# The second half of W_rs split and placed behind the conv units, state work merged over real and imaginary parts

## The chip, the cores and the metric

One Trainium2 chip, all 8 cores. Each core computes 128 of the 1024 positions and runs the same program on its own slice of `x`; the cores exchange nothing. The metric is device time in microseconds (us) of the slowest core. The profile is of one execution and shows the slowest core, here core 1.

## What is computed

One decoder layer in float32, cut to its shape (d = 1024, sequence 1024):

```
h = RMSNorm(x); [u | g | xc | Bc | Cc | gc | rs | rc] = h @ W_in
y = S5_scan(u)  # 32 groups x 16 channels, 64 complex states per group: s_t = a s_(t-1) + B u_t, y = Re(C s) + D u
y = GELU(y); y = y * sigmoid(y @ W_glu + b); y_a = (y * SiLU(g)) @ W_ssm_out
z = Bc * causal_dwconv3(Cc * xc) * SiLU(gc);  y_b = z @ W_conv_out
m = sigmoid(rs) * y_a + sigmoid(rc) * y_b;    x = x + RMSNorm(m @ W_o)
x = x + RMSNorm((p @ W_ple) * sigmoid(x @ W_gate))
```

## The kernel before

Weights come in units of 128 x 1024 floats (0.5 MB). SyncE loads them in the order of `unit_list` into 14 `raw` buffers; a buffer is loaded again when its unit is used up. A unit is worked on in one of two ways. Native: TensorE (PE) multiplies in float32 straight from `raw`; this is so for `gc`, `gs`, `bc`, `xc`, `cc`, `glu` ("channel units", line L1330, 128 or 130 columns) and for `rc` half 1 and both halves of `rs` (`native_rows`, L1342, 512 columns, each matmul two instructions). Split: ScalarE (ACT) copies the unit to a high part rounded to fp32r (`hi_upto`, L503), VectorE (DVE) subtracts to get the low part (`lo_piece`, L725), and PE multiplies three times, high by high, low by high, high by low (`three`, L1302 to L1304); this is so for `wu`, `x`, `rc` half 0 (`EARLY_SPLIT`) and the tail `co`, `so`, `wo`, `ple`, `gate`. High and low parts of the tail go round a ring of nine pairs.

Every engine's order is written out by hand. PE: `u` blocks, `gc`, transposes and the products that give the state of the earlier blocks, `gs`, scan inputs 0 and 1, `rc`, `rs`, `bc`, then `xc` and `cc` pair by pair, `glu`, and the tail: `co` half 0 (needs the conv result `cv` in high and low parts, signal `cv_ready`), `so` half 0 (needs `y2` in both parts, `y2_ready`), `co` and `so` half 1, `wo` and so on. In between stand `outputs(c)` (L1440), which turn the states of `states(c)` into outputs, and `scan_inputs` (L1427). `BANKS` says which of 8 PSUM banks each product takes; `opened` makes PE wait until the previous user of the bank has been read.

VectorE's order: `combine` (a tree over the seven earlier blocks, 2 halves x 3 levels x 8 operations), `first_state`, then `states(0)` to `states(3)`: rotate the inputs by `turn_r`, `turn_i` (4 products, 2 sums), scan each of 4 pairs with its decay for the real and for the imaginary part (8 scans of 128 at L1060), rotate back (4 products, 2 sums of 512). Between them stand `y_in` and `y_out` (GELU, its sigmoid on ScalarE) and `gate_product(half)` (`bc` times SiLU(`gc`), read from the banks of `bc`). Then come, mixed by hand, `conv_product` (`cc` times `xc`), `conv_taps` (behind ScalarE's `last_tap`), `conv_lo`, the low parts of `co` half 0, `so` half 0 and `co` half 1 up to unit 2 (nine), and then `y2` and its low part `y_lo` (L1186, L1188). `link` and `after` wait for VectorE's own earlier instruction. ScalarE runs sigmoids, `xc_copy`, `last_tap`, `conv_hi` and the high parts (`hi_tail`).

## Time and profile before

| | |
|---|---|
| median of 2 runs | 218.31 us (218.02 to 218.59) |
| the profiled execution | 218.56 us; span of its slowest core 216.8 us |
| spans of the cores | 215.6 to 216.8 us |
| VectorE, ScalarE, GpSimd busy | 191.0, 95.2, 1.8 us |
| granted TensorE clock, mean of a core | 0.988 to 0.995 |
| DMA | 58.63 MB, mean 270 GB/s |

The span runs from the first to the last instruction of a core; the device time has some 1.8 us around it. In the rows, "busy" is the time in which an engine executes, a releaser behind "<-" is what ended an idle stretch. Matmuls of one group overlap, so their rate is read from start to start.

### The profile page before, as it was taken

Reading aid. Unit: us, or ns where it says so; the run is one execution under the profiler, and the core shown is the slowest. Engines: PE = TensorE matmul, PEld = TensorE weight load, DVE = VectorE, ACT = ScalarE, POOL = GpSimd, SP = SyncE. Lnnn points to the kernel's source line nnn. Section 1 sums busy time; section 2 is a strip of 40 time slices with the busy share of each in tenths; the row PEclk is TensorE's granted clock in tenths of the full one; section 3 lists DMA queues with packets and bytes.
Section 4 is the critical chain, followed back from the end, with each engine's and each line's share of the span. In section 5 each row is a group of like instructions: output and inputs, shape, how many; then the busy total and the mean of one; then the engine's idle time right before and its main releaser. Section 6 shows DMA issues by size and latency. Waiting matters only on the chain.

```text
span 216.8 us, 3824 instructions; the slowest of 8 cores (215.6 to 216.8 us)
## 1 busy us (share of the span) xinstructions
PE 206.4 (95%) x1434; PEld 176.0 (81%) x1434; DVE 191.0 (88%) x467; ACT 95.2 (44%) x158; POOL 1.8 (1%) x8
## 2 busy tenths in 40 slices
PE   8799999999999999999999999999999899999970
PEld 8688888888999999744459999999997788886860
DVE  0578989999998799999999999986998999988964
ACT  2548577900849913101101000025686944868440
POOL 1000000010000000000000000000000000000000
PEclk9999999999999999999999999999999999999997
DMA  5998999999999879998996789999999999992002
GB/s 101 327 308 227 310 322 328 330 353 321 357 321 283 284 199 263 316 308 296 298 339 218 246 260 290 280 290 279 279 308 264 336 326 358 341 356 98 0 0 97
DMA packets 16866, 58.63 MB, mean 270 GB/s; under 512 B 1872, under 2 KB 2256, under 8 KB 16848
## 3 DMA queue, kind: packets, MB, share of 16 engines
q1 hardware_dynamic: 16704, 58.13, 83.6%
q10 hardware_dynamic: 144, 0.26, 0.5%
q8 instruction: 11, 0.18, 0.3%
q14 instruction: 7, 0.06, 0.1%
HBM read 57.86 MB, written 0.52 MB: 269 GB/s over the span
## 4 chain that ended last, share of the span: by engine, by line
PE 76%; DVE 14%; ACT 3%; DMA 3%; issue 2%; DVEq 0%; ACTq 0%
PE banks L1330 23%; PE banks L1342 10%; PE banks L1302 9%; PE banks L1304 9%; PE banks L1303 9%; DVE ring_lo L725 8%; PE banks L1369 3%; PE banks L1375 3%; PE banks L1372 3%; DMA first_tile<-in_first_in 3%; PE banks L1417 3%; DVE cv L731 2%; PE banks L1401 2%; PE banks L1440 1%; PE banks L1427 1%
## 5 line engine op out<-in xcount | busy, mean ns | idle before, releaser
L1330 PEld LDWEIGHTS banks<-hx,raw 128*128 128x128 f32 x576 | 65.1, 191 | 1.3 <-issue 1.1
L1330 PE MATMUL banks<-hx,raw 128*128 128x128 f32 (+1 forms) x576 | 65.9, 275 | 0.0
L725 DVE TENSOR_TENSOR ring_lo<-raw,ring_hi 128x1024 fp32r<-128x1024 f32 (+1 forms) x44 | 48.8, 1136 | 4.9 <-ACT ring_hi L503 4.4
L503 ACT ACTIVATE ring_hi<-raw 128x1024 fp32r<-128x1024 f32 (+1 forms) x44 | 41.3, 982 | 3.3 <-DMA raw<-in_x_blocks 1.9
L1342 PE MATMUL banks<-raw,hx 128*128 128x512 f32 x48 | 21.0, 594 | 0.0
L1342 PEld LDWEIGHTS banks<-raw,hx 128*128 128x128 f32 x48 | 9.0, 190 | 10.7 <-issue 10.5
L1302 PE MATMUL banks<-wu_hi,ring_hi 128*128 128x512 f32 x32 | 12.6, 392 | 0.0
L1304 PE MATMUL banks<-wu_hi,ring_lo 128*128 128x512 f32 x32 | 12.5, 390 | 0.0
L1303 PE MATMUL banks<-wu_lo,ring_hi 128*128 128x512 f32 x32 | 12.5, 389 | 0.0
L1060 DVE TENSOR_TENSOR_SCAN rot<-small,rot 128x128 f32<-128x128 f32 x32 | 12.4, 465 | 0.0
L559 ACT ACTIVATE gelu_part<-gelu_part 128x128 f32<-128x128 f32 x4 | 1.2, 310 | 23.4 <-DVE gelu_part L1116 23.4
L512 ACT ACTIVATE rows_x<-rows_x 128x1024 f32<-128x1024 f32 x8 | 8.5, 1058 | 3.7 <-DMA rows_x<-in_x_rows 3.7
L1369 PE MATMUL banks<-wu_hi,ring_hi 128*128 128x512 f32 x32 | 8.6, 392 | 1.2 <-ACT wu_hi L487 1.2
L522 ACT ACTIVATE u_prior<-banks,rstd_u 128x512 f32<-128x512 f32 x7 | 4.3, 693 | 11.4 <-DVEq L925 11.4
L1299 PE MATMUL banks<-ones 128*128 128x128 f32 x48 | 8.1, 344 | 1.0 <-POOL ones L460 1.0
L1302 PE MATMUL banks<-ring_hi,xt_hi 128*128 128x256 f32 (+1 forms) x24 | 8.1, 338 | 0.7 <-issue 0.4
L1299 PEld LDWEIGHTS banks<-ones 128*128 128x128 f32 x48 | 7.9, 257 | 1.1 <-POOL ones L460 1.0
L1372 PE MATMUL banks<-wu_hi,ring_lo 128*128 128x512 f32 x32 | 8.6, 389 | 0.0
L1375 PE MATMUL banks<-wu_lo,ring_hi 128*128 128x512 f32 x32 | 8.6, 389 | 0.0
L1369 PEld LDWEIGHTS banks<-wu_hi,ring_hi 128*128 128x128 f32 x32 | 5.9, 188 | 2.5 <-issue 1.3
L1304 PE MATMUL banks<-ring_hi,xt_lo 128*128 128x256 f32 (+1 forms) x24 | 7.7, 320 | 0.0
L1303 PE MATMUL banks<-ring_lo,xt_hi 128*128 128x256 f32 (+1 forms) x24 | 7.6, 319 | 0.0
(202 smaller groups left out, 379.1 us busy)
## 6 DMA issues: line engine op xcount, KB each, us to landing
raw<-in_w_units SPq DMA_DIRECT2D x87, 512.0 KB, 6.8
rows_x<-in_x_rows SPq DMA_DIRECT2D x8, 512.0 KB, 13.5
raw<-in_x_blocks SPq DMA_DIRECT2D x4, 512.0 KB, 11.0
raw<-in_x_slabs SPq DMA_DIRECT2D x3, 512.0 KB, 10.9
...
```

The lines of the kernel that those rows point to most:

```text
L503: S.activation(hi[:, cols], raw_piece(piece), ACT.Copy).then_inc(hi_done, 1)
L725: return V.tensor_tensor(o, a, b, op)
L1060: last = V.tensor_tensor_scan(dst[:, a, :], t("mag")[:, pair].to_broadcast([P, NT]), src[:, a, :], first[:, pair], ALU.mult, ALU.add)
L1299: M.matmul(o[:, 0:P], ones[:], ones[:], start=True, stop=True)
L1302: M.matmul(o, s_hi, m_hi, start=first, stop=False)
L1303: M.matmul(o, s_hi, m_lo, start=False, stop=False)
L1304: return M.matmul(o, s_lo, m_hi, start=False, stop=last)
L1330: last = M.matmul(o[:, cols], w[:, at_k:at_k + P], moving(k), start=(k == 0), stop=(k == k_count - 1))
L1342: last = M.matmul(o, own(k), slot(u)[:, half_cols(j)], start=(k == 0), stop=(k == KD - 1))
L1369: M.matmul(o[b], x_hi[:, b, :], wu_hi[:, k, :], start=(k == 0), stop=False)
L1372: M.matmul(o[b], x_lo[:, b, :], wu_hi[:, k, :], start=False, stop=False)
L1375: last = M.matmul(o[b], x_hi[:, b, :], wu_lo[:, k, :], start=False, stop=(k == KD - 1))
```

## The change

The second half of `rs` is no longer native. Its four units (`LATE_SPLIT`) get high and low parts in buffers of their own and move, on PE and in the load order, from ahead of `bc` to behind the last `cc` unit. `outputs(0)` and `scan_inputs(2)`, `(3)` move behind the second `bc` unit, `outputs(1)` behind the seventh, `outputs(2)` behind `xc` pair 1, `outputs(3)` behind `cc` pair 2. Banks are dealt out anew: `bc` takes 0 and 1, `cc` pair 0 takes 0, `xc` pairs 1 and 2 take 1, `rs` half 1 takes 7.

On VectorE, `combine`, `first_state` and `states` work on real and imaginary parts in one instruction, and one scan of 1024 elements replaces eight. It reads its decay from a table that is 0 at the start of each of the 8 segments (zeroed by GpSimd) and the pair's magnitude elsewhere, which ScalarE writes anew for each `states(c)` (`decay_of`); the start value is added to the first column of each segment. `combine` goes from 48 instructions to 15: per level two products and one sum over all 32 planes, and two sums over 16; `hx_hi` moves behind the early high parts and `hx_lo` behind the first level. `gate_product(0)` and `(1)` move behind `states(1)` and `(2)`.

```diff
-    for name in ("rc", "rs"):
-        units += natural(name, 0, D) + natural(name, 1, D)
+    units += natural("rc", 0, D) + natural("rc", 1, D) + natural("rs", 0, D)
     units += channels("bc", KD)
     for pair in range(KD // 2):
         units += [(name, 2 * pair + i) for name in ("xc", "cc") for i in range(2)]
-    units += channels("glu", KS // 2)
+    units += natural("rs", 1, D) + channels("glu", KS // 2)
     for half in range(2):
         units += natural("co", half, D) + natural("so", half, SSM_W)
...
 EARLY_SPLIT = natural("rc", 0, D)
+LATE_SPLIT = natural("rs", 1, D)
 
 
 def job_of(u):
...
-    BANKS += [(("rs", 0), (2,)), (("y", 0), (3,)), (("bu", 1), (4, 5, 6, 7)), (("rs", 1), (0,)), (("bc", 0), (1,))]
-    BANKS += [(("bc", 1), (2,)), (("xc", 0), (0,)), (("cc", 0), (4,)), (("xc", 1), (5,)), (("cc", 1), (6,))]
-    BANKS += [(("xc", 2), (7,)), (("cc", 2), (0,)), (("xc", 3), (1,)), (("cc", 3), (2,)), (("glu", 0), (3,))]
+    BANKS += [(("rs", 0), (2,)), (("y", 0), (3,)), (("bc", 0), (0,)), (("bu", 1), (4, 5, 6, 7)), (("bc", 1), (1,))]
+    BANKS += [(("xc", 0), (2,)), (("cc", 0), (0,)), (("xc", 1), (1,)), (("cc", 1), (2,)), (("xc", 2), (1,))]
+    BANKS += [(("cc", 2), (4,)), (("xc", 3), (5,)), (("cc", 3), (6,)), (("rs", 1), (7,)), (("glu", 0), (3,))]
     BANKS += [(("co", 0), (4,)), (("so", 0), (5,)), (("co", 1), (6,)), (("m_t", 0), (3,)), (("so", 1), (7,))]
     BANKS += [(("wo", 0), (0,)), (("wo", 1), (1,)), (("m_t", 1), (4,)), (("ple", 0), (2,)), (("ple", 1), (3,))]
...
+            def decay_of(c):
+
+
+                act.wait_ge(q_ready, 1)
+                if c:
+                    act.wait_ge(scan_done, c)
+                S.activation(decay[:, :, :, 1:NT],
+                             mag[:, 4 * c:4 * c + 4].unsqueeze(1).unsqueeze(3).to_broadcast([P, 2, 4, NT - 1]),
+                             ACT.Copy).then_inc(decay_ready, 1)
...
-            act.wait_ge(hx_ready, 1)
-            wait_used(act, ("x", NPRIOR))
-            S.activation(hx_hi[:], hx[:, :, HALO:TX], ACT.Copy).then_inc(hx_hi_done, 1)
...
+            act.wait_ge(hx_ready, 1)
+            S.activation(hx_hi[:], hx[:, :, HALO:TX], ACT.Copy).then_inc(hx_hi_done, 1)
...
+            decay_of(0)
             sigmoid_gate("rc", 0)
+            decay_of(1)
             sigmoid_gate("rc", 1)
             sigmoid_gate("rs", 0)
-            sigmoid_gate("rs", 1)
+            decay_of(2)
             gelu(0)
-            gelu(1)
+            decay_of(3)
             def xc_copy(pair):
                 job = ("xc", pair)
...
             xc_copy(0)
+            gelu(1)
+            xc_copy(1)
+            hi_tail("rs", 1, 0)
             gelu(2)
-            xc_copy(1)
+            last_tap(0)
+            last_tap(1)
+            hi_tail("rs", 1, 1)
+            conv_hi(0)
+            xc_copy(2)
+            hi_tail("rs", 1, 2)
+            conv_hi(1)
+            last_tap(2)
+            hi_tail("rs", 1, 3)
             gelu(3)
-            last_tap(0)
-            conv_hi(0)
-            last_tap(1)
-            conv_hi(1)
             hi_tail("co", 0, 0)
-            xc_copy(2)
-            hi_tail("co", 0, 2)
-            last_tap(2)
-            hi_tail("co", 0, 3)
             conv_hi(2)
             xc_copy(3)
+            hi_tail("co", 0, 2)
+            last_tap(3)
+            hi_tail("co", 0, 3)
+            conv_hi(3)
             hi_tail("co", 1, 0)
-            last_tap(3)
-            hi_tail("co", 1, 1)
-            conv_hi(3)
+            sigmoid_gate("rs", 1)
             hi_tail("co", 1, 2)
...
             def states(c):
 
                 q = slice(4 * c, 4 * c + 4)
-                tr, ti = turn_r[:, q, :], turn_i[:, q, :]
-                r0, r1, r2, r3, r4, r5 = (w[:] for w in rot)
-                w_r, w_i = (rotated_inputs(c, ri) for ri in range(2))
+                tr, ti = (w[:, q, :].unsqueeze(1).to_broadcast([P, 2, 4, NT]) for w in (turn_r, turn_i))
+                x, y, r = (w[:] for w in rot)
+                w = both_inputs(c)
 
                 wait_side(dve, ("in", c | 1))
-                V.tensor_tensor(r0, tr, w_r, ALU.mult)
-                m1 = mark(tt(r1, ti, w_i, ALU.mult))
-                V.tensor_tensor(r2, tr, w_i, ALU.mult)
-                V.tensor_tensor(r3, ti, w_r, ALU.mult).then_inc(bu_read, 1)
+                m1 = mark(tt(x, w, tr, ALU.mult))
+                V.tensor_tensor(y, w, ti, ALU.mult).then_inc(bu_read, 1)
                 after(m1)
-                m1 = mark(tt(r0, r0, r1, ALU.add))
                 dve.wait_ge(bu_read, c + 1)
-                m2 = mark(tt(r2, r2, r3, ALU.subtract))
-
-                def scan(dst, src, first):
-                    for a in range(4):
-                        pair = slice(4 * c + a, 4 * c + a + 1)
-                        last = V.tensor_tensor_scan(dst[:, a, :], t("mag")[:, pair].to_broadcast([P, NT]),
-                                                    src[:, a, :], first[:, pair], ALU.mult, ALU.add)
-                    return mark(last)
-
-                after(m1)
-                m1 = scan(r4, r0, t("qr"))
-                after(m2)
-                m2 = scan(r5, r2, t("qi"))
-                after(m1)
-                V.tensor_tensor(r0, tr, r4, ALU.mult)
-                V.tensor_tensor(r3, ti, r4, ALU.mult)
-                after(m2)
-                m1 = mark(tt(r1, ti, r5, ALU.mult))
-                m2 = mark(tt(r2, tr, r5, ALU.mult))
+                V.tensor_tensor(x[:, 0], x[:, 0], y[:, 1], ALU.add)
+                link(tt(x[:, 1], x[:, 1], y[:, 0], ALU.subtract))
+                dve.wait_ge(q_ready, 1)
+                link(tt(x[:, :, :, 0], x[:, :, :, 0], twice("q")[:, :, q], ALU.add))
+                dve.wait_ge(decay_zeroed, 1)
+                dve.wait_ge(decay_ready, c + 1)
+                V.tensor_tensor_scan(r.rearrange("p r i t -> p (r i t)"), decay[:].rearrange("p r i t -> p (r i t)"),
+                                     x.rearrange("p r i t -> p (r i t)"), 0.0, ALU.mult, ALU.add).then_inc(scan_done, 1)
+                dve.wait_ge(scan_done, c + 1)
+                m1 = mark(tt(x, r, tr, ALU.mult))
+                m2 = mark(tt(y, r, ti, ALU.mult))
                 if c >= 2:
 
                     wait_side(dve, ("out", c - 2))
                 after(m1)
-                V.tensor_tensor(s_r[c % 2][:], r0, r1, ALU.subtract)
                 after(m2)
-                V.tensor_tensor(s_i[c % 2][:], r2, r3, ALU.add).then_inc(state_ready, 1)
+                V.tensor_tensor(s_r[c % 2][:], x[:, 0], y[:, 1], ALU.subtract)
+                V.tensor_tensor(s_i[c % 2][:], x[:, 1], y[:, 0], ALU.add).then_inc(state_ready, 1)
 
                 dve.wait_ge(state_ready, c + 1)
 
...
+            c_blocks()
+            lo_tail(*EARLY_SPLIT[2])
+            lo_tail(*EARLY_SPLIT[3])
+            dve.wait_ge(v_ready, G // 4)
+            combine("a1", slice(0, 6, 2), slice(1, 6, 2))
             dve.wait_ge(hx_hi_done, 1)
             V.tensor_tensor(hx_lo[:], hx[:, :, HALO:TX], hx_hi[:].bitcast(f32), ALU.subtract).then_inc(hx_split, 1)
-            c_blocks()
-            lo_tail(*EARLY_SPLIT[2])
-            for half in range(2):
-                if half == 1:
-                    lo_tail(*EARLY_SPLIT[3])
-                pairs = slice(PAIRS // 2 * half, PAIRS // 2 * (half + 1))
-                dve.wait_ge(v_ready, G // 8 * (half + 1))
-                for _ in combine(t("a1r"), t("a1i"), slice(0, 6, 2), slice(1, 6, 2), pairs):
-                    pass
-                for _ in combine(t("a2r"), t("a2i"), slice(0, 7, 4), slice(2, 7, 4), pairs):
-                    pass
-                for _ in combine(t("a4r"), t("a4i"), slice(0, 1), slice(4, 5), pairs):
-                    pass
+            combine("a2", slice(0, 7, 4), slice(2, 7, 4))
+            combine("a4", slice(0, 1), slice(4, 5))
             dve.wait_ge(b_raw_loaded, 16)
-            after(first_state())
+            first_state()
 
             dve.wait_ge(u_f_ready, 1)
             states(0)
             states(1)
             y_in(0)
+            gate_product(0)
             states(2)
             y_in(1)
             y_out(0)
+            gate_product(1)
             states(3)
             y_out(1)
             y_in(2)
-            gate_product(0)
             y_out(2)
-            y_in(3)
-            y_out(3)
-            gate_product(1)
-            dve.wait_ge(y1_ready, KS)
-            dve.wait_ge(sgs_ready, 1)
             def conv_lo(pair):
                 k = slice(2 * pair, 2 * pair + 2)
                 dve.wait_ge(cv_hi_done, pair + 1)
                 V.tensor_tensor(cv_lo[:, k], cv[:, k], cv_hi[:, k].bitcast(f32), ALU.subtract).then_inc(cv_ready, 1)
 
             conv_product(0)
-            link(tt(sgs[:], y1[:], sgs[:], ALU.mult))
+            lo_tail("rs", 1, 0)
+            conv_product(1)
             conv_taps(0)
-            conv_product(1)
+            lo_tail("rs", 1, 1)
             conv_lo(0)
             conv_taps(1)
+            lo_tail("rs", 1, 2)
+            conv_lo(1)
+            conv_product(2)
+            lo_tail("rs", 1, 3)
+            y_in(3)
+            conv_taps(2)
+            y_out(3)
             lo_tail("co", 0, 0)
-            conv_lo(1)
+            dve.wait_ge(y1_ready, KS)
+            dve.wait_ge(sgs_ready, 1)
+            link(tt(sgs[:], y1[:], sgs[:], ALU.mult))
+            conv_lo(2)
             lo_tail("co", 0, 1)
-            conv_product(2)
+            conv_product(3)
             lo_tail("co", 0, 2)
-            conv_taps(2)
+            conv_taps(3)
             lo_tail("co", 0, 3)
-            conv_lo(2)
-            lo_tail("so", 0, 1)
-            conv_product(3)
-            lo_tail("co", 1, 0)
-            conv_taps(3)
-            lo_tail("co", 1, 1)
             conv_lo(3)
             lo_tail("co", 1, 2)
             dve.wait_ge(glu_sig, 1)
...
             for u in EARLY_SPLIT:
                 natural_unit(u, o, hx_hi, hx_lo, KD)
             native_rows("rc", (1,), {})
-            native_rows("rs", (0, 1), {(1, 2): first_outputs})
-            channel_units("bc", 0, KD, {2: lambda: outputs(1)})
+            native_rows("rs", (0,), {})
+            channel_units("bc", 0, KD, {1: first_outputs, 6: lambda: outputs(1)})
             for pair in range(KD // 2):
                 for name in ("xc", "cc"):
                     for i in range(2):
                         channel_unit((name, 2 * pair + i), own_and_halo, KD, TX)
-                    if (name, pair) == ("xc", 0):
+                    if (name, pair) == ("xc", 1):
                         outputs(2)
-                    if (name, pair) == ("xc", 1):
+                    if (name, pair) == ("cc", 2):
                         outputs(3)
+            o = opened(("rs", 1))
+            for u in LATE_SPLIT:
+                natural_unit(u, o, hx_hi, hx_lo, KD)
             pe.wait_ge(y1_ready, KS)
             for i in range(KS // 2):
                 channel_unit(("glu", i), lambda k: y1[:, k, :], KS)
```

On VectorE, `states` before (`rot` are its work buffers, `banks` the PSUM input, `small` the decays and start values):

```order
L1048 TENSOR_TENSOR rot_92<-turn_r,banks 128x512
L725 TENSOR_TENSOR rot_93<-turn_i,banks 128x512
L1050 TENSOR_TENSOR rot_94<-turn_r,banks 128x512
L1051 TENSOR_TENSOR rot_95<-turn_i,banks 128x512
L725 TENSOR_TENSOR rot_92<-rot_92,rot_93 128x512
L725 TENSOR_TENSOR rot_94<-rot_94,rot_95 128x512
L1060 SCALAR_TENSOR_TENSOR rot_96<-small,rot_92 128x128 x4
L1060 SCALAR_TENSOR_TENSOR rot_97<-small,rot_94 128x128 x4
L1069 TENSOR_TENSOR rot_92<-turn_r,rot_96 128x512
L1070 TENSOR_TENSOR rot_95<-turn_i,rot_96 128x512
L725 TENSOR_TENSOR rot_93<-turn_i,rot_97 128x512
L725 TENSOR_TENSOR rot_94<-turn_r,rot_97 128x512
```

and now, from `states(2)`:

```order
L768 TENSOR_TENSOR rot_98<-banks,turn_r 128x1024
L1094 TENSOR_TENSOR rot_99<-banks,turn_i 128x1024
L1097 TENSOR_TENSOR rot_98<-rot_98,rot_99 128x512
L768 TENSOR_TENSOR rot_98<-rot_98,rot_99 128x512
L768 TENSOR_TENSOR rot_98<-rot_98,small 128x8
L1103 SCALAR_TENSOR_TENSOR rot_100<-decay,rot_98 128x1024
L768 TENSOR_TENSOR rot_98<-rot_100,turn_r 128x1024
L768 TENSOR_TENSOR rot_99<-rot_100,turn_i 128x1024
L1113 TENSOR_TENSOR s_r_102<-rot_98,rot_99 128x512
L1114 TENSOR_TENSOR s_i_104<-rot_98,rot_99 128x512
```

Products and sums cover both parts at once, a sum over 8 elements is new, and the eight scans (printed here as SCALAR_TENSOR_TENSOR) are one.

On VectorE behind the last gate product, before (`xcs` is the conv product, `cv` the taps' result, `ring_lo` a low part):

```order
L969 TENSOR_TENSOR sg<-banks,sg 128x512
L1090 TENSOR_TENSOR xcs<-banks,xcs 128x260
L725 TENSOR_TENSOR sgs<-y_146,sgs 128x512
L731 SCALAR_TENSOR_TENSOR cv<-xcs,first_tile,cv 128x128 x4
L1106 TENSOR_TENSOR cv<-cv,sg 128x256
L1090 TENSOR_TENSOR xcs<-banks,xcs 128x260
L1162 TENSOR_TENSOR cv_lo<-cv,cv_hi 128x256
L731 SCALAR_TENSOR_TENSOR cv<-xcs,first_tile,cv 128x128 x4
L1106 TENSOR_TENSOR cv<-cv,sg 128x256
L725 TENSOR_TENSOR ring_lo_72<-raw_59,ring_hi_63 128x1024
L1162 TENSOR_TENSOR cv_lo<-cv,cv_hi 128x256
L725 TENSOR_TENSOR ring_lo_73<-raw_60,ring_hi_64 128x1024
```

and now, from the last `y_out` ahead of the conv work:

```order
L1156 TENSOR_TENSOR y_150<-y_150,gelu_part 128x128
L1124 TENSOR_TENSOR xcs<-banks,xcs 128x260
L768 TENSOR_TENSOR late_lo_89<-raw_53,late_hi_85 128x1024
L1124 TENSOR_TENSOR xcs<-banks,xcs 128x260
L774 SCALAR_TENSOR_TENSOR cv<-xcs,first_tile,cv 128x128 x4
L1140 TENSOR_TENSOR cv<-cv,sg 128x256
L768 TENSOR_TENSOR late_lo_90<-raw_54,late_hi_86 128x1024
L1186 TENSOR_TENSOR cv_lo<-cv,cv_hi 128x256
L774 SCALAR_TENSOR_TENSOR cv<-xcs,first_tile,cv 128x128 x4
L1140 TENSOR_TENSOR cv<-cv,sg 128x256
L768 TENSOR_TENSOR late_lo_91<-raw_55,late_hi_87 128x1024
L1186 TENSOR_TENSOR cv_lo<-cv,cv_hi 128x256
```

Four subtractions into `late_lo` have come in between the conv steps, the product into `sgs` has moved further down.

On PE, the last native unit of `rs` with the first of `bc`, and the last `cc` units with what follows, before:

```order
L1342 MATMUL banks<-raw_60,hx 128x512 x2
L1330 MATMUL banks<-hx,raw_61 128x128 x8
L1330 MATMUL banks<-hx,raw_62 128x128 x8
L1330 MATMUL banks<-hx,raw_49 128x128 x8
...
L1330 MATMUL banks<-hx,raw_54 128x130 x8
L1330 MATMUL banks<-hx,raw_55 128x130 x8
L1330 MATMUL banks<-hx,raw_56 128x130 x8
L1330 MATMUL banks<-y_146,raw_57 128x128 x8
```

and now, the last `cc` units, the first and last matmuls of the late half, and `glu`:

```order
L1359 MATMUL banks<-hx,raw_51 128x130 x8
L1359 MATMUL banks<-hx,raw_52 128x130 x8
L1331 MATMUL banks<-late_hi_85,hx_hi 128x512
L1332 MATMUL banks<-late_lo_89,hx_hi 128x512
...
L1332 MATMUL banks<-late_lo_92,hx_hi 128x512
L1333 MATMUL banks<-late_hi_88,hx_lo 128x512
L1359 MATMUL banks<-y_150,raw_57 128x128 x8
L1359 MATMUL banks<-y_150,raw_58 128x128 x8
```

The native rows of `rs` half 1 are gone from ahead of `bc`; 24 split matmuls stand between `cc` and `glu`.

## Rows read from the trace of the kernel before

**Rows 1.** Page, part 1: busy us (share of the span), instructions.

```profile
PE 206.4 (95%) x1434; PEld 176.0 (81%) x1434; DVE 191.0 (88%) x467; ACT 95.2 (44%) x158; POOL 1.8 (1%) x8
```

**Rows 2.** Waits of PE: us in total, times, longest.

```profile
PE banks L1302 <- DVE y_lo L1188: 0.7, 1, 0.7
```

**Rows 3.** Windows: length, busy (count) of PE, PEld, DVE, ACT, POOL; clock, DMA, GB/s.

```profile
96.20:139.57 43.37, 43.37 (x335) 33.36 (x334) 43.09 (x87) 2.80 (x6) 0.00 (x0) 1.00 0.87 276
139.57:168.81 29.24, 28.58 (x240) 26.94 (x239) 25.29 (x52) 16.83 (x33) 0.00 (x0) 1.00 0.94 289
...
168.80:194.40 25.60, 25.59 (x116) 21.16 (x117) 23.92 (x33) 17.21 (x22) 0.00 (x0) 1.00 1.00 345
```

**Rows 4.** Timeline of VectorE at `y_lo`: start, us, line, operation, idle before.

```profile
168.06 0.69 DVE L1188 TENSOR_TENSOR y_lo<-y,y_hi 128x512 fp32r<-128x512 f32 x1 [0.70 <-ACT y_hi L658]
```

**Rows 5.** Timeline of PE, 91 to 176 us.

```profile
91.22 19.04 PE L1342 MATMUL banks<-raw,hx 128*128 128x512 f32 x44
110.19 0.43 PE L1440 MATMUL banks<-s_r,c_cols 128*32 128x128 f32 x8
...
113.69 5.52 PE L1330 MATMUL banks<-hx,raw 128*128 128x128 f32 x48
...
133.00 7.43 PE L1330 MATMUL banks<-hx,raw 128*128 128x130 f32 x64
...
168.81 0.50 PE L1302 MATMUL banks<-ring_hi,y_hi 128*128 128x512 f32 x1 [0.66 <-DVE y_lo L1188]
...
171.69 0.39 PE L1302 MATMUL banks<-ring_hi,cv_hi 128*128 128x512 f32 x1
...
175.77 0.60 PE L1392 MATMUL banks<-ident,sig_rc 128*128 128x128 f32 x4
```

**Rows 6.** Timeline of ScalarE, 154 to 161 us.

```profile
154.26 0.69 ACT L575 ACTIVATE cv<-xcs,first_tile 128x128 f32<-128x128 f32 x2 [1.00 <-DVE xcs L1090]
...
157.55 2.94 ACT L503 ACTIVATE ring_hi<-raw 128x1024 fp32r<-128x1024 f32 x3
```

**Rows 7.** Timeline of VectorE: `states(0)`, its end, and five low parts.

```profile
96.20 0.69 DVE L1048 TENSOR_TENSOR rot<-turn_r,banks 128x512 f32<-128x512 f32 x1
...
99.80 3.11 DVE L1060 TENSOR_TENSOR_SCAN rot<-small,rot 128x128 f32<-128x128 f32 x8
102.81 0.68 DVE L1069 TENSOR_TENSOR rot<-turn_r,rot 128x512 f32<-128x512 f32 x1
...
105.81 0.69 DVE L1080 TENSOR_TENSOR s_i<-rot,rot 128x512 f32<-128x512 f32 x1
106.53 0.69 DVE L1048 TENSOR_TENSOR rot<-turn_r,banks 128x512 f32<-128x512 f32 x1
...
185.28 5.77 DVE L725 TENSOR_TENSOR ring_lo<-raw,ring_hi 128x1024 fp32r<-128x1024 f32 x5 [0.26 <-ACT ring_hi L503]
```

**Rows 8.** Groups by form: VectorE with (L731 `cv`) and without a pointer.

```profile
L731 DVE SCALAR_TENSOR_TENSOR cv<-xcs,first_tile,cv 128x128 f32<-128x128 f32 x16 | 4.9, 349 | 0.8 <-ACT cv L575 0.7
...
L731 DVE SCALAR_TENSOR_TENSOR gelu_part<-y 128x128 f32<-128x128 f32 x4 | 1.2, 292 | 0.1
```

**Rows 9.** Windows of PE after its last matmul, core 2, then core 1.

```profile
208.00:210.00 2.00, 0.45 (x4) 1.00 0.00 0
210.00:211.00 1.00, 0.00 (x0) 0.79 0.00 0
...
208.00:210.00 2.00, 1.86 (x16) 1.00 0.00 0
...
214.00:215.00 1.00, 0.00 (x0) 0.52 0.58 219
```

**Rows 10.** Timeline of PE, the `ones` matmuls at the start and near the end.

```profile
0.99 6.57 PE L1299 MATMUL banks<-ones 128*128 128x128 f32 x36 [0.99 <-POOL ones L460]
...
194.41 1.50 PE L1299 MATMUL banks<-ones 128*128 128x128 f32 x12
195.75 0.93 PE L1392 MATMUL banks<-ident,x 128*128 128x128 f32 x7
```

123 lines of the change are left out of this document (73 added, 50 removed).

## The prediction

> **What bounds the kernel now.** I read the page first. TensorE (PE) is busy for 95% of the span and VectorE (DVE) for 88% [rows 1], so both must be followed. The waits of PE say how much of PE's time is not its own work: inside the body one wait only, 0.7 us, for `y_lo` from VectorE [rows 2]. So up to 168 us the end moves one for one with PE's own work, as long as nobody makes PE wait more. The two windows show how near VectorE is to doing that: 43.09 of 43.37 us busy while it works on the states, 25.29 of 29.24 us on the way to `y_lo` [rows 3]. The chain of waits there runs through VectorE, not PE: low parts, `y2`, ScalarE's `y_hi`, `y_lo` [rows 4], and only then the matmuls of `so` [rows 5]. Behind it PE works without a gap: 25.59 of 25.60 us [rows 3]. Whatever delays `y_lo` beyond PE's arrival therefore goes into the time in full.
>
> **PE's part: a gain of 1.4 us.** The 44 rows of native half-rows are 22 matmuls (two records each) in 110.19 - 91.22 = 18.97 us [rows 5], 0.862 each, 6.90 for the 8 of `rs` half 1. Split, the same half is 24 matmuls; 18 such take 175.77 - 171.69 = 4.08 us, 0.227 each [rows 5], so 5.44. Gain 6.90 - 5.44 = 1.46, rounded to 1.4. The channel units do not change (48 matmuls 5.5 us, three units, 1.79 each [rows 5]).
>
> **A new wait of PE, 0.5 us.** `xc` pair 1 now needs bank 1, free only after `gate_product(1)`, which stands behind states(2) on VectorE. PE has `rs` half 0 through at 105.0 (91.22 + 16 x 0.862). Then come eight `bc` units (14.3), outputs(0) and (1) and the scan inputs ((113.69 - 110.19) - 2 x 0.862 = 1.7 [rows 5] with outputs(0), 0.6 more for outputs(1)), and four `xc`/`cc` units of 1.84 (7.43 for four [rows 5]): 128.9. VectorE gets there at 129.3 (below). PE waits 0.5. Net gain of PE 0.9. The other moved pieces have slack: `hx_lo` now ends at 85.4 (the fourth early low part ends 77.3, the five merged ops of the first combine take 6.9, the subtraction 1.2), PE wants it at 85.6 (24 matmuls of 0.227 ahead of 91.22 [rows 5], rounded); that 0.2 us of cover is all there is. ScalarE's four `decay` copies (0.95 each) cost nothing, as it is busy for 2.80 of 43.37 us there [rows 3]; without that cover each would hold up its scan. Behind the first of them queue the `rc` sigmoids, which free bank 0 for `bc`: `first_state` ends near 96, copy and sigmoid by 99, PE wants the bank at 105.0. SyncE's one new wait, `post_row` for the end of the late `rs` half, is over at 158, before that load's turn.
>
> **VectorE's state work.** Start to start, 512 elements take 0.60 us, 1024 take 1.135 ((5.77 - 1.23)/4) [rows 7]: about 0.067 fixed and 1.04 ns per element. Waiting for one's own predecessor costs 0.12 more (106.53 - 105.81 - 0.60) [rows 7]. Merging saves just the 0.067, as no element is saved. Per `states`: two products 2.27 + 0.12; two sums 1.20 + 0.12; the new 8-element add 0.20; the scan S + 0.12; two products 2.27 + 0.12; two sums 1.20 + 0.12: 7.74 + S.
> The scan S is in no row. Eight scans of 128 take 3.01 us start to start, 0.377 each [rows 7]. Outer bounds: all above the fixed part of a plain op is per instruction, 0.24 + 1024 x 1.04 = 1.3 us; or nothing shrinks, 3.0 us. Nearer: with the fixed part of a tensor_tensor, (0.377 - 0.067)/128 = 2.42 ns per element, 2.55 us. But the old scans take their first value by a pointer, the new one a constant; the same tensor-scalar op of 128 elements takes 349 ns with a pointer and 292 without [rows 8]. Taking 0.057 off gives 1.98 ns and 2.10 us. I take 2.27, nearer to this row.
> The Trainium skill, in "DVE: opcode table, instruction layouts, handler registers and perf-mode slots", section 6 (Datapath and trigger behaviour), has the built-in scan run at half throughput. By that alone, 2.08 ns per element, S would be about 2.25 and the sum below would stay within 0.1 us. By that rule, the trace agrees: the scans of rows 7 lie between the two readings.
> So states take 10.0 us instead of 10.33 (106.53 - 96.20 [rows 7]): 0.3 each, 1.3 in all, not more. The merged combines lose their fixed parts too, but `hx_lo` (1.13) moves in among them from a place where it filled an idle stretch: states(0) starts at 95.9 instead of 96.2. Timetable: states(0), (1) to 116.0; first `y` step 0.9 and `gate_product(0)` 0.6; states(2) to 127.5; 1.1 for the `y` steps; `gate_product(1)` ends 129.3.
>
> **VectorE's new work: 4.5 us.** Four low parts of 1024 elements, 4 x 1.135 = 4.54, stand between conv_product(0) and `y_lo`, in the stretch where VectorE was already last. All nine ring low parts of before stay ahead of `y_lo`. Its idle time there was 29.24 - 25.29 = 3.95 us [rows 3]; the largest piece, 1.4 at the first `co` low part, and four of 0.15 to 0.35 ahead of taps and low parts go, since other work now stands there: 2.35 less. One of 1.75 comes in, at the fourth late low part: 0.6 less in all. That part waits for its high part, which ScalarE copies behind last_tap(2), and that needs conv_product(2), ended at 149.75; taps 0.6 and copy 1.05 ((2.94 - 1.04) / 2 = 0.95 start to start) [rows 6] end at 151.45, VectorE is free at 149.7.
> Sum for `y_lo`: -0.3 (start) - 1.3 (states) + 4.54 - 0.6 (waits) = +2.3. It ended at 168.06 + 0.69 = 168.75 [rows 4] and now ends at 171.05. PE, which started there at 168.81 after 0.66 of idling, arrived at 168.15 [rows 5] and now arrives 0.9 earlier, 167.2. PE's wait grows from 0.7 to 3.9 us, and its restart moves from 168.81 to 171.1: **+2.3 us**.
>
> **The clock.** PE has not stood still that long in the body. After the last matmul (core 2: 208 + 0.45, core 1: 208 + 1.86) the granted clock falls from 1.00 to 0.50, 2.4 to 1.2 GHz: on core 2 within 210 to 211 us, some 2.1 us later, on core 1 at about 214, 4.2 later [rows 9]. The other six fell 2.2 to 4.9 us after their last matmul, two of them at 2.2 and 2.3. With a standstill of 3.9 us, some cores restart at 1.2 GHz. The price is in the warm-up: 36 records of `ones` matmuls take 6.57 us on core 1, and between 5.99 and 6.94 on the eight cores, while 12 of the same take 195.75 - 194.41 = 1.34 at full clock, so 36 take 4.0 [rows 10]: 2.0 to 2.9 us lost until the clock is up. I take 2.3. The Trainium skill ("TensorE: Matmul & The Clock Gate", Part 1: The HAM clock gate) states the rule that the throttled clock is the default and activity releases it; by that rule the wait costs twice, and both readings of the trace agree. The time is that of the slowest core, so one core suffices. Cores differ by 1.2 us (215.6 to 216.8); the fall may miss core 1, for which I take 0.4 off.
> Total: +2.3 + 2.3 - 0.4 = +4.2. From the span 216.8 this gives 221.0. The profiled execution took 218.56, 1.76 beyond its span and 0.25 over the median 218.31. On the median: 218.31 + 4.2 = 222.5, rounded with the doubt about the fall to **222.4 us**.
>
> **The rivals.**
> A, the above: VectorE late and a clock fall, 222.4, own range 221.3 to 223.6. Chance 0.57.
> B, VectorE late, no fall on a core that matters: 218.31 + 2.3 = 220.6. For it: core 1 kept its clock 4.2 us [rows 9]. Against: one core is enough. Chance 0.14.
> C, the other side: the new scan is cheap. With S = 1.3, the outer bound, `y_lo` comes 4 x 0.97 = 3.9 us earlier than in A, 1.6 earlier than before, and PE meets it with hardly a wait: 218.31 - 1.6 = 216.7, to which the clock adds nothing. It turns from slower to faster at S = 1.7 (2.3 / 4 below 2.27). Against it stands the row without a pointer [rows 8], which asks for 2.1. Chance 0.12.
> D, the scan does not shrink: S of 2.55 to 3.0 makes `y_lo` 1.1 to 2.9 later than in A, 223.5 to 225.3, middle 224.4. Chance 0.17.
> That the change does not do what it says is part of C and D: the half is surely split, since PE's order shows it.
>
> **How the numbers follow.** The likeliest is A. The range leaves out C and the upper part of D: 219.5 to 224.4; A's and B's ranges are in it, with D's lower half, some 0.8. About 2% is what a measurement of this kernel can tell from no change: below 213.94 or above 222.68. Faster by 2% is 4.4 us, more than PE's whole gain and its one wait together: 0.02. Above 222.68 lies nearly half of A (0.57 x 0.42 = 0.24) and almost all of D: 0.40. Within: 0.58.
>
> **What would show it.** Right: the waits of PE list `y_lo` with 3.5 to 4.5 us and a small wait at the first `xc` unit of pair 1; the scan's row reads x4 with 2.2 to 2.6 us; the windows from 171 us on show a clock below 1.00 on three or more cores; the `rs` matmuls from `late_hi` take 5.4 us together. Wrong: `y_lo` costs PE under 1 us (then S or VectorE's waits were misjudged), the clock stays 1.00 over the wait on all cores (B), or PE first waits elsewhere, at `hx_lo` near 85.6, at `late_lo`, or for a DMA, which no row of PE shows today [rows 2].

## The result, and the profile after

The changed kernel takes **223.35 us** (median of 11 runs, 222.64 to 224.93), the kernel before 218.59 beside it: a ratio of 1.0223, 95% interval 1.0197 to 1.0249. The prediction said 222.4. The change is slower; whether by more than 2% the interval leaves open. The profiled execution took 223.18 us, with a span of 221.4 on core 3. In some executions, whatever the kernel, several cores run at a mean clock of 0.81 to 0.88 from start to end; the times and ratios here are of executions without such cores, and of e1 to e4, whose chip was in that state nearly throughout, only the spans of the other cores are read, called undisturbed below.

First the page (busy times, the granted clock in fortieths of the span, two groups), then two waits of PE and one of VectorE (in total, times, longest).

```profile
PE 207.5 (94%) x1442; PEld 179.4 (81%) x1442; DVE 191.6 (87%) x396; ACT 103.2 (47%) x166; POOL 1.9 (1%) x9
...
PEclk9999999999999999999999999999997599999996
...
L578 ACT ACTIVATE decay<-small 128x1016 f32<-128x1016 f32 x4 | 4.2, 1051 | 27.9 <-DVE rot L1103 16.8
...
L1103 DVE TENSOR_TENSOR_SCAN rot<-decay,rot 128x1024 f32<-128x1024 f32 x4 | 9.2, 2292 | 0.1
```

```profile
PE banks L1331 <- DVE y_lo L1217: 4.1, 1, 4.1
...
PE banks L1359 <- DVE sg L1022: 0.7, 1, 0.7
```

```profile
DVE late_lo L768 <- ACT late_hi L530: 1.8, 1, 1.8
```

PE is as busy as before, VectorE too [rows 1], with 71 instructions fewer: merging took away instructions, not work. The wait for `y_lo` went from 0.7 [rows 2] to 4.1 us, and the clock row has a dip that it did not have in the body before. The windows (core 3, columns as in [rows 3]) put the dip in the stretch right behind the wait:

```profile
95.30:139.02 43.72, 42.99 (x375) 36.75 (x374) 42.17 (x50) 9.51 (x13) 0.11 (x1) 1.00 0.89 273
139.02:170.95 31.93, 27.81 (x209) 25.25 (x208) 28.46 (x54) 19.88 (x36) 0.00 (x0) 0.97 0.96 298
170.95:176.20 5.25, 5.25 (x13) 4.12 (x13) 4.37 (x5) 4.27 (x5) 0.00 (x0) 0.51 1.02 334
176.20:197.00 20.80, 20.80 (x97) 17.20 (x96) 18.05 (x20) 11.00 (x15) 0.00 (x0) 1.00 0.97 308
```

VectorE's busy time on the way to `y_lo` rose from 25.29 [rows 3] to 28.46 us. PE's timeline there:

```profile
129.06 3.85 PE L1359 MATMUL banks<-hx,raw 128*128 128x130 f32 x32 [0.73 <-DVE sg L1022]
...
152.10 0.48 PE L1331 MATMUL banks<-late_hi,hx_hi 128*128 128x512 f32 x1
...
170.95 0.79 PE L1331 MATMUL banks<-ring_hi,y_hi 128*128 128x512 f32 x1 [4.12 <-DVE y_lo L1217]
171.54 0.63 PE L1332 MATMUL banks<-ring_lo,y_hi 128*128 128x512 f32 x1
171.97 0.63 PE L1333 MATMUL banks<-ring_hi,y_lo 128*128 128x512 f32 x1
...
176.20 0.39 PE L1331 MATMUL banks<-ring_hi,cv_hi 128*128 128x512 f32 x1
```

That is the whole difference of the slowest cores of the two profiled executions. PE restarts at 170.95 instead of 168.81 [rows 5]: 2.1 us. The 12 matmuls of `so` half 0 then take 176.20 - 170.95 = 5.25 us, start to start 0.43, where they took 171.69 - 168.81 = 2.88 [rows 5]: 2.4 us. From there to the end it is 221.4 - 176.2 = 45.2 us against 216.8 - 171.69 = 45.1. So 2.1 + 2.4 = 4.5, beside 4.6 between the two times (223.18 - 218.56). The two rows are of different cores, and core 1 was the latest of its eight before; how the sum divides depends on that. On the mean of the eight cores `y_lo` starts 2.5 us later (core 1: 168.06 to 169.11, core 3: 167.45 to 170.20), the way from the first to the twelfth matmul of `so` grows by 1.8 (2.64 to 4.47), and the span by 4.6.

VectorE's timeline, with the rows that answer to [rows 4] and [rows 7]:

```profile
95.32 1.22 DVE L768 TENSOR_TENSOR rot<-banks,turn_r 128x1024 f32<-128x1024 f32 x1
...
99.31 2.29 DVE L1103 TENSOR_TENSOR_SCAN rot<-decay,rot 128x1024 f32<-128x1024 f32 x1
...
128.32 0.68 DVE L1022 TENSOR_TENSOR sg<-banks,sg 128x512 f32<-128x512 f32 x1
...
151.29 1.22 DVE L768 TENSOR_TENSOR late_lo<-raw,late_hi 128x1024 fp32r<-128x1024 f32 x1 [1.77 <-ACT late_hi L530]
...
163.14 5.77 DVE L768 TENSOR_TENSOR ring_lo<-raw,ring_hi 128x1024 fp32r<-128x1024 f32 x5
168.82 0.69 DVE L1215 TENSOR_TENSOR y<-glu_gate,sgs 128x512 f32<-128x512 f32 x1
170.20 0.69 DVE L1217 TENSOR_TENSOR y_lo<-y,y_hi 128x512 fp32r<-128x512 f32 x1 [0.70 <-ACT y_hi L701]
```

The five low parts in one row are what stands between `cv_lo` and `y`. Three of them belong to `co` half 1, which PE reads only after `so` half 0, the very matmuls that wait.

### The profile page after: what moved, and what is told of

The parts are those of the page before. It is cut to its first block, busy times and chain, and to the rows that moved or that the text cites. A ratio compares the mean times of both kernels' runs of the same rounds, so it can differ in the third digit from the quotient of the medians.

```text
span 221.4 us, 3807 instructions; the slowest of 8 cores (219.6 to 221.4 us)
## 1 busy us (share of the span) xinstructions
PE 207.5 (94%) x1442; PEld 179.4 (81%) x1442; DVE 191.6 (87%) x396; ACT 103.2 (47%) x166; POOL 1.9 (1%) x9
## 4 chain that ended last, share of the span: by engine, by line
PE 48%; DVE 37%; issue 6%; ACT 5%; DMA 3%; DVEq 0%; ACTq 0%
PE banks L1359 10%; PE banks L1331 8%; PE banks L1332 8%; PE banks L1333 8%; DVE ring_lo L768 8%; DVE rot L768 6%; DVE tree L768 4%; PE banks L1398 3%; PE banks L1401 3%; PE banks L1404 3%; DVE rot L1103 3%; DMA first_tile<-in_first_in 3%; DVE v_all L768 2%; PE banks L1430 2%; DVE rot L1094 2%
## 5 line engine op out<-in xcount | busy, mean ns | idle before, releaser
L578 ACT ACTIVATE decay<-small 128x1016 f32<-128x1016 f32 x4 | 4.2, 1051 | 27.9 <-DVE rot L1103 16.8
L1371 PE MATMUL banks<-raw,hx 128*128 128x512 f32 x32 | 13.9, 592 | 0.0
L1371 PEld LDWEIGHTS banks<-raw,hx 128*128 128x128 f32 x32 | 6.1, 190 | 7.3 <-issue 7.2
L1103 DVE TENSOR_TENSOR_SCAN rot<-decay,rot 128x1024 f32<-128x1024 f32 x4 | 9.2, 2292 | 0.1
L1331 PE MATMUL banks<-ring_hi,y_hi 128*128 128x512 f32 x8 | 4.2, 530 | 4.1 <-DVE y_lo L1217 4.1
```

The costliest lines, as they stand in the source:

```text
L1103: V.tensor_tensor_scan(r.rearrange("p r i t -> p (r i t)"), decay[:].rearrange("p r i t -> p (r i t)"), x.rearrange("p r i t -> p (r i t)" ...
L1331: M.matmul(o, s_hi, m_hi, start=first, stop=False)
L1371: last = M.matmul(o, own(k), slot(u)[:, half_cols(j)], start=(k == 0), stop=(k == KD - 1))
```

## The experiments

The theory: (1) the four late low parts make `y_lo` late, merging wins back only a little of it, and PE stands still; (2) the standstill lets the clock fall, so that it costs twice. The rivals: the slow matmuls have another cause; or the later place of `rs` half 1, its banks and its order are at fault, not its low parts. Ratios are to the kernel before, run on the same chip. For the undisturbed cores of e1 to e4 the measure is their mean span: 216.0 us in the kernel before on that chip (20 cores), 220.9 in the changed kernel on its own chip (96).

**e1 and e9: PE kept at work through the standstill.**

```diff
+                o = opened(("so", half))
+                if half == 0:
+                    keep_clock(o, 17)
                 pe.wait_ge(y2_ready, 1)
-                o = opened(("so", half))
```

> The changed kernel with 17 matmuls on `ones` (they write the bank that the first matmul of so half 0 then overwrites) issued ahead of PE's wait for y_lo, so that PE works through most of the standstill of 4.1 us instead of idling; nothing else moves. Theory A (the standstill lets the clock fall, and the 12 matmuls of so half 0 then run at 0.43 us instead of 0.23): no granted clock below 1.00 around 171 us, so half 0 in about 2.9 us instead of 5.2, the time 2.2 to 2.4 lower than the changed kernel's 223.35, so 221.0, a ratio to before of 1.011. Rival B (the slow matmuls have another cause, such as contention with VectorE or a late operand, or the chip counts only real work): no change, 223.3, ratio 1.022.

> The kernel of e1 once more, on another chip, since the chip of e1 ran most of its cores at a low clock throughout (its times, 244.51 against 242.75 before, say nothing here; its two undisturbed cores had spans of 218.3 and 218.8 and so half 0 at full clock). Theory A: a ratio of 1.010 to 1.013, about 221.0, every core's mean clock at 0.988 or more. Rival B: 1.022 as in the changed kernel.

e1: mean span of eight undisturbed cores 218.8 us. e9: 221.94 us against 219.19, ratio **1.0104** (1.0065 to 1.0143), so 1.2% less than the changed kernel's; theory A held in both. PE's timeline of e9, core 7 (the 17 matmuls on `ones` are two records each):

```profile
168.27 3.96 PE L1328 MATMUL banks<-ones 128*128 128x128 f32 x34
172.54 0.50 PE L1331 MATMUL banks<-ring_hi,y_hi 128*128 128x512 f32 x1 [0.32 <-DVE y_lo L1217]
172.88 0.39 PE L1332 MATMUL banks<-ring_lo,y_hi 128*128 128x512 f32 x1
...
175.18 0.39 PE L1333 MATMUL banks<-ring_hi,y_lo 128*128 128x512 f32 x1
```

The first and the twelfth matmul of `so` start 2.64 us apart here, 4.86 in the changed kernel on core 3 (170.95 to 175.81). `y_lo` is no earlier than it was (PE starts `so` at 171.1 on the mean of the eight cores, at 170.4 in the changed kernel), the wanted operands are the same, VectorE and the loads work beside PE as before; only PE's idleness is gone, and all eight cores show 1.00 between 170 and 175 us. So the slow matmuls were the clock, the clock fell because PE stood still, and that was about half of the loss.

**e2 and e10: VectorE's own wait removed** (the fourth late high part copied earlier).

```diff
-            hi_tail("rs", 1, 2)
+            hi_tail("rs", 1, 3)
             conv_hi(1)
             last_tap(2)
-            hi_tail("rs", 1, 3)
```

> The changed kernel with ScalarE's copy of the fourth late high part made ahead of conv_hi(1) and last_tap(2) instead of behind them. It removes VectorE's wait of 1.77 us at the fourth late low part. Theory A (all of VectorE's work up to y_lo is on the path): y_lo comes 1.2 to 1.8 us earlier, PE's wait falls from 4.1 to 2.3 to 2.9, and the time by 1.2 to 1.8, to 221.5 to 222.1; where the shorter standstill also keeps the clock up on all cores, another 2.3 go, to 219.3. Rival B (the stretch before y_lo is bound by ScalarE's chain or by the ring's loads, so that VectorE waits the same time at a later operation): no change, 223.3.

> The kernel of e2 once more, on another chip. On its two undisturbed cores PE waited 2.2 us for y_lo instead of 4.1, and one core kept its clock (0.996, span 217.0) while the other lost it (0.982, 219.6). Theory A (the clock falls on a core by its own luck at a standstill of 2.2 us, and the time is that of the slowest of eight cores): y_lo saves 1.8, but nearly every run still has a core that fell, so 221.4 to 221.8, ratio 1.013 to 1.016, with mean clocks of both kinds (0.99 and 0.98) in each run. Rival B (2.2 us is too short for the fall on a quiet chip): all cores at 0.988 or more, 219.3, ratio 1.004.

e2: mean span of six undisturbed cores 217.9. e10: 221.81 us, ratio **1.0123** (1.0069 to 1.0177). PE's wait is 2.2 us, a little under the 2.3 to 2.9 expected. It does not save the clock: in e10 the first and the twelfth matmul of `so` start 2.6 us apart on cores 1, 3 and 4, and 3.6 to 4.2 apart on the other five. The rows of core 0 and, behind them, of core 3:

```profile
168.66 0.50 PE L1330 MATMUL banks<-ring_hi,y_hi 128*128 128x512 f32 x1 [2.23 <-DVE y_lo L1216]
169.00 0.48 PE L1331 MATMUL banks<-ring_lo,y_hi 128*128 128x512 f32 x1
169.27 0.63 PE L1332 MATMUL banks<-ring_hi,y_lo 128*128 128x512 f32 x1
...
172.88 0.39 PE L1332 MATMUL banks<-ring_hi,y_lo 128*128 128x512 f32 x1
```

```profile
168.82 0.50 PE L1330 MATMUL banks<-ring_hi,y_hi 128*128 128x512 f32 x1 [2.18 <-DVE y_lo L1216]
169.16 0.39 PE L1331 MATMUL banks<-ring_lo,y_hi 128*128 128x512 f32 x1
...
171.45 0.39 PE L1332 MATMUL banks<-ring_hi,y_lo 128*128 128x512 f32 x1
```

Same program, same standstill, and one core loses 1.6 us that the other does not. The slowest core is the time, so VectorE's 1.8 us are saved and the clock's loss mostly stays. Theory A of e10 held in kind; its ratio, 1.013 to 1.016, was put a little too high.

**e3: `y` and `y_lo` ahead of the three low parts of `co` half 1.**

```diff
-            lo_tail("co", 1, 2)
+            lo_tail("so", 0, 1)
             dve.wait_ge(glu_sig, 1)
...
+            lo_tail("co", 1, 2)
             dve.wait_ge(pt_hi_done, 1)
```

On ScalarE, not shown, the high copies that these low parts need and the second `rs` sigmoid move behind `y_hi` as well.

> The changed kernel with the three low parts of co half 1 (and ScalarE's high copies of two of them and the second rs sigmoid) moved behind y2 and y_lo; no work is removed. Theory A (the late y_lo is a matter of VectorE's order and costs twice, by itself and by the clock): y_lo ends 3.4 earlier, at about 167.5, PE waits under 1.2 us, the clock stays at 1.00, the time falls by 3.4 + 2.3 = 5.7 to 217.6, a ratio of 0.997. Rival B (VectorE is full up to the end of the body, so that the moved low parts are then waited for at co half 1): PE's wait only moves, y_lo 0.7 and ring_lo 2 to 3 us, and the time falls by 1 to 3, to 220.3 to 222.3.

PE's timeline, core 2:

```profile
167.07 0.50 PE L1333 MATMUL banks<-ring_hi,y_hi 128*128 128x512 f32 x1 [0.69 <-DVE y_lo L1218]
...
176.78 0.66 PE L1423 MATMUL banks<-ident,sig_rc 128*128 128x128 f32 x4 [2.62 <-DVE sig_rc L1234]
```

`y_lo` costs PE 0.7 again and the clock stays at 1.00 on the two undisturbed cores, as theory A had it, but 2.6 us of waiting stand at the first merge now: VectorE has the same work, and PE meets the delay ten microseconds later. The undisturbed cores had spans of 216.9 to 223.3 (mean 219.4, of 14). So theory A's time (217.6, a span of 215.8) was wrong and rival B's right, though B had looked for the wait at a low part and not at the merge: reordering moves the wait. (e3 was run on one chip alone.)

**e4 and e5: that order, with everything that waited moved forward.** e4 adds e2's edit and puts `gate_product(1)` inside `states(2)`, behind the products that follow its scan. e5 also puts the merges of half 0 ahead of the low parts that PE wants later:

```diff
-            lo_tail("co", 1, 3)
             merge_conv(0)
-            lo_tail("so", 1, 1)
             merge_ssm(0)
```

> The order of the last run (y2 and y_lo ahead of co half 1's low parts) with the fourth late high part early and with gate_product(1) inside states(2), behind its scan, so that bank 1 is free 9 us before PE wants it. It joins three edits. Theory A: VectorE's wait of 1.77 and PE's of 0.7 at bank 1 go too, y_lo is there at about 166, ahead of PE's arrival at 165.8 or within 0.5 of it; nothing of VectorE's is waited for in the body, and PE's gain of 1.4 from the split half shows at last: before minus 1.4 to 2.0, 216.6 to 217.2, a ratio of 0.991 to 0.994. Rival B (behind the body the end is bound by VectorE's merges, which the late low parts now push back): 218.3 or more, ratio 1.00.

> The order of e4 (y2 and y_lo ahead of co half 1's low parts, fourth late high part early, gate_product(1) inside states(2)) and the two merges of half 0 right behind co half 1's first three low parts, ahead of the fourth and of the low parts of so half 1. Theory A (the split half is worth its 1.4 us on PE as soon as no low part stands ahead of something that PE wants sooner): no wait of PE over 0.3 us in the body, none at the first transposes of the merged half, the clock at 1.00 until the last matmul of the body, 1.4 to 2.0 below before: a ratio of 0.991 to 0.994. Rival B (VectorE is full through the merges, so that something else is late: the fourth low part of co half 1, or a merge): a wait of 1 to 2.6 us at one of them, a ratio of 0.998 to 1.01.

e4: mean span of six undisturbed cores 217.2, so slower than before (216.0), not faster; theory A missed, rival B's 218.3 or more fits. No trace of e4 has an undisturbed core, so its waits are not known. e5: 219.47 us, ratio **1.0054** (1.0035 to 1.0074). Its waits of PE (core 3):

```profile
PE banks L1420 <- DVE sig_rc L1233: 1.0, 1, 1.0
...
PE banks L1330 <- DVE m_lo L1238: 0.9, 1, 0.9
```

No wait for `y_lo`, none at bank 1, and yet 1.9 us of waits for the merges and the merged half's low part: rival B again. The four late low parts are 4.5 us of an engine that has no 4.5 us to spare in this stretch. Part of e5's time is still open: in four of its six runs two neighbouring cores (6 and 7, or 2 and 3) showed a mean clock near 0.968 and spans of 217.3 to 218.1, where the others had about 216. The two runs without such a pair took 218.26 and 218.93 us, beside 218.43 before, so the pair may be all of e5's 0.5%. The profiled execution was one without it, so no trace here tells what that is.

**e6, e7: the change in three steps.** e6 is the merging alone, with `rs` half 1 native at its old place, and the banks, gate products and conv work in their old order. e7 is the changed kernel with `rs` half 1 late, but native (its copies and low parts on ScalarE and VectorE go as well):

```diff
...
-            o = opened(("rs", 1))
-            for u in LATE_SPLIT:
-                natural_unit(u, o, hx_hi, hx_lo, KD)
+            native_rows("rs", (1,), {})
```

> The merging of VectorE's state work alone (one scan for four pairs, products and sums over real and imaginary parts, ScalarE's decay copies); rs half 1 stands and runs as in the kernel before (native rows behind half 0, no late low parts), and so do the banks and the order of the convolution. Theory A (merging saves VectorE 0.22 us per states(), 1.0 in all with the earlier start, and PE's only wait on VectorE was 0.7): the wait for y_lo goes, PE's work is unchanged, the time falls by 0.4 to 0.7, ratio 0.996 to 0.998. Rival B (the merging itself costs, by the later hx_lo or by the decay copies that hold up a scan): ratio 1.00 to 1.005.

> The changed kernel with rs half 1 at its new, late place but native, not split: no late high and low parts on ScalarE and VectorE, 8 native units of 0.86 us on PE instead of 24 matmuls of 0.23. It parts the place from the split. Theory A (the four low parts are what makes y_lo late): VectorE's work ahead of y_lo falls by 4.5 and its wait of 1.8 goes, y_lo ends near 164, PE arrives 1.4 later than in the changed kernel and does not wait for it; the time is PE's own: before - 0.7 (no y_lo wait) + 0.7 (the wait at bank 1), 218.0 to 218.8, ratio 0.999 to 1.002. Rival B (the later place itself is bad, by its banks and by the order of ScalarE): PE waits 1 us or more in the convolution or at rs, ratio over 1.008.

e6: 218.20 us, ratio **0.9984** (0.9969 to 0.9998). e7: 218.53, **1.0012** (0.9992 to 1.0032), with PE's 0.7 at bank 1 and no wait for `y_lo`. Theory A held in e7; e6 came out just above its 0.996 to 0.998. So merging gains 0.2% and the later place costs 0.3%, both hardly more than these intervals can tell, while the split, by itself 1.4 us less work on PE, costs 2.1% (1.0012 to 1.0223). The rival of the late place falls.

**e8: the cheap scan made real.** Only the real half is scanned; the imaginary half of the states is left out, and the products read the real half twice.

```diff
-                V.tensor_tensor_scan(r.rearrange("p r i t -> p (r i t)"), decay[:].rearrange("p r i t -> p (r i t)"),
-                                     x.rearrange("p r i t -> p (r i t)"), 0.0, ALU.mult, ALU.add).then_inc(scan_done, 1)
+                V.tensor_tensor_scan(r[:, 0].rearrange("p i t -> p (i t)"), decay[:, 0].rearrange("p i t -> p (i t)"),
+                                     x[:, 0].rearrange("p i t -> p (i t)"), 0.0, ALU.mult, ALU.add).then_inc(scan_done, 1)
+                r = r[:, 0].unsqueeze(1).to_broadcast([P, 2, 4, NT])
```

> The changed kernel with each scan run over the real half only (512 of 1024 elements); the imaginary half of the states is not scanned, and the products behind it read the real half twice, so that part of the computation is left out. It is the rival's cheap scan made real. The scan takes 1.2 us instead of 2.29, y_lo comes 4 x 1.1 = 4.4 earlier, at 166.5. Theory A (VectorE's total up to y_lo sets the end once PE idles for it): PE's wait at bank 1 goes with gate_product(1) 3.3 earlier, so PE arrives at 166.1 and waits 0.5 for y_lo, no fall of the clock: -4.3 - 2.3 from the changed kernel, 216.9, ratio 0.992. Rival B (ScalarE's high parts or gelu steps pace the stretch after the states, so that VectorE waits for them instead): y_lo comes only 2 to 3 earlier, PE waits 1.5 to 2.5, ratio 0.998 to 1.012.

216.91 us, ratio **0.9933** (0.9908 to 0.9958). The scan's group (busy, mean ns) and PE's wait, core 1:

```profile
L1103 DVE TENSOR_TENSOR_SCAN rot<-decay,rot 128x512 f32<-128x512 f32 x4 | 4.9, 1225 | 0.1
```

```profile
PE banks L1332 <- DVE y_lo L1218: 0.8, 1, 0.8
```

4 x (2.29 - 1.23) = 4.3 us less on VectorE took 6.4 us off the time. Theory A held: VectorE's total on the way to `y_lo` decides, and each microsecond of it was worth 1.5 here, since the clock's fall goes with it. It is also the prediction's rival C made real, at the price that C gave it (216.7).

**e11 and e12: half the split, and a wait for a load taken out.** e11 is e5 with two of the four units split, the other two native behind them (`LATE_SPLIT = natural("rs", 1, D)[:2]`). e12 adds:

```diff
-                    sp.dma_start(ple_row[:], ple_norm.partition_broadcast(P)).then_inc(rows_loaded, 16)
+                    sp.dma_start(ple_row[:], ple_norm.partition_broadcast(P)).then_inc(gains_loaded, 16)
...
             merge_conv(1)
+            lo_tail("wo", 0, 1)
+            merge_ssm(1)
             lo_tail("wo", 1, 1)
-            merge_ssm(1)
...
-            dve.wait_ge(rows_loaded, 48)
+            dve.wait_ge(rows_loaded, 32)
...
             lo_tail("gate", 1, 3)
+            dve.wait_ge(gains_loaded, 16)
```

> The order of e5, and only two of the four units of rs half 1 are split (the other two run native behind them), so that VectorE has two late low parts instead of four: 2.27 us less. In e5 PE waited 1.0 for the first merge and 0.9 for m_lo. Theory A (VectorE was too full by about 2 us in e5, and that alone ate PE's gain): both waits go, PE's gain is 0.7 from the split and 0.7 from the y_lo wait of before, the time 217.0 to 217.4, ratio 0.993 to 0.996. Rival B (a denser PE is paid for elsewhere, as in e5, where two cores of some runs showed a clock of 0.967 and a span of 218, with no wait to explain it): ratio 1.000 to 1.005.

> The kernel of e11 with two more edits. The load of ple_row gets a semaphore of its own, waited for where ple_row is first read; so far VectorE's first norm product waits for it with the two loads that it does need. And merge_ssm(1) stands one low part earlier. In e11 VectorE waited 2.05 us for ple_row at 192.94 (in the kernel before it was there in time, since everything came later), PE then 0.85 and 0.22 for x1, and 0.65 for the second merge. Theory A (a load that lands at about 192 to 193 whatever PE does was the floor under e6, e7 and e11, and hid what they gained): the wait for ple_row goes, PE's waits for x1 fall to 0.3 or less and the one at the merge to 0.1, the time 0.8 to 1.5 below e11, ratio to before 0.991 to 0.995: a kernel that beats both. Rival B (the traffic of the loads itself, not this semaphore, sets the end, so that the wait moves to x_own or to the gate's weights): ratio 0.997 to 1.000.

e11: 218.88 us, ratio **0.9984** (0.9957 to 1.0011), between its two expectations. VectorE's timeline, core 7, and PE's:

```profile
192.94 0.69 DVE L1263 SCALAR_TENSOR_TENSOR og<-banks,post_row 128x512 f32<-128x512 f32 x1 [2.05 <-DMA ple_row<-in_ple_norm]
```

```profile
182.32 0.66 PE L1417 MATMUL banks<-ident,sig_rc 128*128 128x128 f32 x4 [0.65 <-DVE sig_rc L1230]
...
196.09 0.84 PE L1417 MATMUL banks<-ident,x 128*128 128x128 f32 x4 [0.85 <-DVE x L1269]
```

VectorE waits 2.05 us for a row of gains that `og` doesn't read. The slowest cores of e6, e7 and e8 have the wait too (1.8, 2.2 and 1.5 us), those of the kernels before and after have none. But it is not new: in the kernel before three other cores have it (0, 5 and 6: 1.0, 1.3 and 1.4 us). VectorE's wait on core 6 of the kernel before:

```profile
DVE og L1238 <- DMA ple_row<-in_ple_norm: 1.4, 1, 1.4
```

Nor does the load land at a fixed time: from issue to landing it took 17.3 to 21.1 us on the eight cores there, and the three with 20.5 or more are those that wait. In the changed kernel no core has the wait: it took 15.2 to 17.9 us there, and `og` came some 4 us later. e12: 217.77 us against 218.92, ratio **0.9940** (0.9917 to 0.9964). On its core 1 nothing of another engine's holds PE up by more than 0.3 us once `wu` is done (at the start, which no edit touches, PE waits 2.1 for `wu_hi` there, 1.2 on core 1 of the kernel before):

```profile
PE banks L1330 <- DVE m_lo L1236: 0.3, 1, 0.3
```

So a kernel with both ideas, half as much of the one, and with the separate wait is faster than before by 0.6% and than the changed one by 2.8% (0.9940 / 1.0223). What each part gives is not shown. e12 has two edits over e11, and the intervals of the two just overlap. Without the separate wait the half split (e11) and no split at all (e6) have the same ratio, 0.9984. The separate wait with e6, or with the kernel before, was not run and could give as much.

## Why the prediction was right, and where its terms were off

- **PE's gain, 1.4 us:** the 24 matmuls start between 152.10 and 157.41, so with the last one's 0.23 they take 5.5 us (5.44 predicted). PE arrives at 166.83 (170.95 - 4.12), 0.4 earlier than the 167.2 predicted.
- **The wait at bank 1:** 0.5 predicted, 0.7 measured; PE came at 128.3, not 128.9, and `gate_product(1)` ended at 129.0, not 129.3.
- **`hx_lo`:** ends at 84.65, predicted 85.4; PE first reads it at 85.34 and doesn't wait. (91.22 less 24 x 0.227 is 85.8 and not 85.6, so the cover was put too small.)
- **The scan:** 2.29 us, between the bounds 2.10 and 2.55, 2.27 taken. e8's 1.23 us for 512 elements makes the slope (2.29 - 1.23)/512 = 2.1 ns per element, twice the 1.04 of the plain operation [rows 7]. Rivals C and D fall with it. The Trainium skill's page "DVE: opcode table, instruction layouts, handler registers and perf-mode slots", section 6, has the scan at half throughput; the trace agrees.
- **The states:** start to start 105.43 - 95.32 = 10.11 us each, 10.0 predicted, since the products take 2.45 to 2.49 a pair and not 2.39. The four save 0.9, not 1.3. The start went the other way: 95.32, so 0.9 earlier and not 0.3. Two misses of 0.4 and 0.6, nearly equal and opposite; the sum of 1.6 came to 1.8. That it came so near is partly luck: the kernel before is read on core 1, its latest to start, and this one on core 3. On the mean of the eight cores states(0) starts 0.5 earlier, and the sum is 1.4.
- **The waits of VectorE:** 1.77 at the fourth late low part (1.75 predicted). `y_lo` ended at 170.89, predicted 171.05: +2.14 against 168.75 before, +2.5 on the mean of the eight cores.
- **The clock:** 2.4 us lost in the 12 matmuls on the slowest core, 2.3 predicted (1.8 on the mean of the eight), and e9 shows the cause. **The step that missed is the 0.4 taken off** because the fall might spare the slowest core: in the profiled execution the first and the twelfth matmul of `so` start 3.84 to 4.86 us apart on the eight cores, 2.64 at full clock (e9), so none was spared; the mean clocks of the other runs' cores, 0.973 to 0.988 against 0.988 to 0.995 before, point the same way. Without it the sum is +4.6, and the times say +4.6 (profiled) and +4.8 (medians). It is also why the time, 223.35, lies above 222.68, where the prediction had put 0.40 against 0.58 for within 2%. The rule cited from the Trainium skill ("TensorE: Matmul & The Clock Gate", Part 1: The HAM clock gate) has the slow clock as the default and activity releasing it; the trace agrees, with 0.51 in the window from 170.95 on, behind the standstill, and 1.00 in the next.
- **What the prediction did not see:** VectorE's wait for `ple_row`. It read the slowest core, which has none, while three other cores of the same execution do (e11). By the rival C the time would have been 216.7; e8 gave 216.9 with 1.5 us of that wait on its slowest core.
